# Dilated attention: far keys only with queries of the same rest of 4, and the norm row and the first four weight units at the head

## What was changed

A query at a distance over 128 from a key needs it only if the two have the same rest modulo 4. The change keeps the last two blocks of 128 keys (near) as they were, and takes all keys before them (far) by their rest r of 4: query columns are stored in the order (rest, index), each rest has 32 queries of the block and 32(i-1) far keys, and its scores are a product of their own, into 32 partitions of the bank. The scores of a unit are then 128, 256, 288, 320, 352, 384, 416 and 448 columns wide for i = 0 to 7, in place of 128(i+1), and fill 1, 2, 3, 3, 3, 3, 4 and 4 blocks to turn. The values of the far keys come as four products for each block of far keys and head, with 32 moving columns each; the values are stored to memory by rows and read back ordered by rest. The output is put in order again as it is normalised. At the head, the norm row comes as one row and is spread over the partitions by TensorE (two products with a row of ones) and copied by VectorE; there are four raw buffers for the first slab, and its four units are loaded, and split, in another order beside the first two x tiles.

```diff
@@ constants
-    dist = (q[:, None] + 896) - np.arange(1024)[None, :]
+    u, r, col = (q % 32)[:, None], (q // 32)[:, None], np.arange(448)[None, :]
+    dist = np.where(col < 192, 4 * u - 4 * col + 896, 128 + 4 * u + r - (col - 192))
...
+        def far_keys(i):
+            return 32 * (i - 1) if i else 0
+
+        def blocks(name, s):
+            i = unit(name, s)[0]
+            if name != "dil":
+                return [128 * j for j in range(i + 1)]
+            n = far_keys(i)
+            return [n + 128 * j for j in range(min(i + 1, 2))] + list(range(0, n, 128))
...
         def groups(name, s):
-            n = unit(name, s)[0] + 1
+            n = len(blocks(name, s))
             return [(j0, min(4, n - j0)) for j0 in range(0, n, 4)]
...
                         for m_ in maps_of(name):
+                        at_col = blocks(name, q)
...
-                                mk = pe.tr(Bk[b][:, 128 * j:128 * j + 128], slot(name, q, m_)[:, (j0 + j) * 128:(j0 + j + 1) * 128], ident)
+                                x = at_col[j0 + j]
+                                mk = pe.tr(Bk[b][:, 128 * j:128 * j + 128], slot(name, q, m_)[:, x:x + 128], ident)
...
+            wait_all(pe, [load["norm_in"], table["ones"]])
+            for k in range(2):
+                m = pe.mm(Bk[4 + k], ones_row, n_in_row[0:1, 512 * k:512 * k + 512], True, True)
+            m.then_inc(*mm_done("norm_in"))
...
+            def scores_dil(i, g, N):
+                n, near = far_keys(i), 128 * max(i - 1, 0)
+                half_ = lambda x, m_: x[64 * m_:64 * m_ + 64, g, :]
+                parts = [(m_, 0, slice(0, 128), slice(n, N), half_(qT2, m_)[:, 128 * i:128 * i + 128], half_(kT2, m_)[:, near:128 * i + 128], True, True)
+                         for m_ in range(2)]
+                if n:
+                    parts += [(m_, 0, slice(32 * r, 32 * r + 32), slice(0, n), half_(qT2, m_)[:, 128 * i + 32 * r:128 * i + 32 * r + 32],
+                               half_(kT2, m_)[:, r:4 * n:4], True, True) for r in range(4) for m_ in range(2)]
+                return parts
...
-                for j in range(i + 1):
+                near = min(i + 1, 2)
+                far = [(f, min(128, far_keys(i) - 128 * f)) for f in range(len(blocks("dil", q)) - near)]
+                for j in range(near):
...
+                for f, n in far:
+                    pe.wait_ge(*load["vp", f])
+                    for r in range(4):
+                        for m_ in range(2):
+                            h = 2 * g + m_
+                            pe.mm(Bk[b][64 * m_:64 * m_ + 64, 32 * r:32 * r + 32], VP[f][0:n, r, 64 * h:64 * h + 64],
+                                  p_turned("dil", q, m_)[0:n, 128 * (near + f) + 32 * r:128 * (near + f) + 32 * r + 32], False,
+                                  f == len(far) - 1 and r == 3)
...
@@ vector
-            for t in range(2):
-                scale_h(t)
+            dve.memset(ones_row, 1.0).then_inc(*table("ones"))
+            dve.wait_ge(*mm_done["norm_in"])
+            dve.copy(n_in_row, PS[:, 2048:3072]).then_inc(*table("norm_in"))
+            scale_h(0)
+            W.lo(dve, ("start", 0))
             dve_parts(dve, ("h", 0), 8, 0)
-            for j in range(3):
+            W.lo(dve, ("start", 1))
+            scale_h(1)
+            for j in (2, 3):
                 W.lo(dve, ("start", j))
...
@@ gpsimd
+            for t in range(6):
+                po.wait_ge(*out_act["v2", t])
+                store.go(po, ("v2", t), rowd[128 * t:128 * t + 128, :], V2[:, t, :])
...
@@ sync
-            get("norm_in", n_in_row, row("norm_in"))
-            W.load_until(sp, ("start", 0))
+            get("norm_in", n_in_row[0:1, :], a["norm_in"])
+            W.load_until(sp, ("start", 1))
             get(("x", 1), xr[:, 1, :], xsrc[:, 1, :])
-            W.load_until(sp, ("start", 2))
+            W.load_until(sp, ("start", 3))
...
+            for f in range(2):
+                get(("vp", f), VP[f], rowd[512 * f:512 * f + 4 * VP[f].shape[0], :].rearrange("(w r) d -> w r d", r=4))
```

More of the change, by code:

```diff
@@ L228, in start @@
         self.made = self.used = self.slot_i = self.raw_i = 0
-        self.slots, self.raw_n, self.may_grow = 6, 3, True
-        self.slot_user, self.raw_user, self.held = [None] * 6, [None] * 3, [False] * 6
+        self.slots, self.raw_n, self.may_grow = 6, 4, True
+        self.slot_user, self.raw_user, self.held = [None] * 6, [None] * 4, [False] * 6
         self.at, self.upto, self.loaded, self.extra, self.extra_raw, self.extra_place = {}, {}, 0, {}, {}, []
@@ L390, in program @@
         store = Loads([signal(f"store{i}", 16) for i in range(8)])
-        w_raw = [signal(f"w_raw{i}", 16) for i in range(3)]
+        w_raw = [signal(f"w_raw{i}", 16) for i in range(4)]
         w_hi, w_lo, w_used = signal("w_hi"), signal("w_lo"), signal("w_used")
@@ L459, in program @@
         vd3 = vd.rearrange("p (t d) -> p t d", t=8)
+        rowd = nc.dram_tensor("rows_kept", [1024, 512], F32, kind="Internal").ap()
         sgd4 = sgd.rearrange("p (c k t d) -> p c k t d", c=2, k=2, t=8)
@@ L473, in stat @@
             return st[:, columns[name]:columns[name] + n]
-        W = Weights([RAWS[:, 1024 * j:1024 * j + 1024] for j in range(3)], WR, [RR[:, 4096 + 2048 * j:6144 + 2048 * j] for j in range(2)],
+        W = Weights([RAWS[:, 1024 * j:1024 * j + 1024] for j in range(3)] + [R[:, 11264:12288]], WR, [RR[:, 4096 + 2048 * j:6144 + 2048 * j] for j in range(2)],
                     w_raw, w_hi, w_lo)
@@ L478, in program @@
         for c0 in (0, 512, 1024):
-            W.slab(w_in, c0)
+            W.slab(w_in, c0, raws=3 if c0 else 4)
         for c0 in (3264, 4288, 2752):
@@ L519, in wait_all, with pe_tokens_steps @@
                 e.wait_ge(*m)
-        def pe_tokens_steps(pe, key, n, t, us, waits, last, emptied):
+        def pe_tokens_steps(pe, key, n, t, us, waits, last, emptied, later=()):
             b = bank[key] = allb.next()
@@ L528, in pe_tokens_steps @@
             for j, (u, wh, wl) in enumerate(us):
-                pe.wait_ge(*w_lo[u])
+                wait_all(pe, [w_lo[u]] + (list(later) if j == 2 else []))
                 for k in range(2):
@@ L544, in pe_tokens_steps, with pe_tokens @@
                 yield
-        def pe_tokens(pe, key, n, t, us, waits, last, emptied):
-            for _ in pe_tokens_steps(pe, key, n, t, us, waits, last, emptied):
+        def pe_tokens(pe, key, n, t, us, waits, last, emptied, later=()):
+            for _ in pe_tokens_steps(pe, key, n, t, us, waits, last, emptied, later):
                 pass
@@ L649, in units @@
             return 16 if name == "mla" else 32
+        def far_keys(i):
[6 more added lines that the diff above has]
+            return [n + 128 * j for j in range(min(i + 1, 2))] + list(range(0, n, 128))
         def keys_of(name, s):
-            return 128 * (unit(name, s)[0] + 1)
+            i = unit(name, s)[0]
+            return far_keys(i) + min(256, 128 * (i + 1)) if name == "dil" else 128 * (i + 1)
         def groups(name, s):
-            n = unit(name, s)[0] + 1
+            n = len(blocks(name, s))
             return [(j0, min(4, n - j0)) for j0 in range(0, n, 4)]
@@ L695, in pe_attention @@
                     last = {m_: k for k, (m_, *_) in enumerate(parts)}
-                    for k, (m_, n0, n1, l_, r_, start, stop) in enumerate(parts):
+                    for k, (m_, n0, rows, cols, l_, r_, start, stop) in enumerate(parts):
                         b = score_bank(s, m_, N, n0)
                         wait_all(pe, free[b])
-                        mk = pe.mm(Bk[b][:, 0:n1 - n0], l_, r_, start, stop)
+                        mk = pe.mm(Bk[b][rows, cols], l_, r_, start, stop)
                         if k == last[m_]:
@@ L805, in program @@
         n_in_row = R[:, 10240:11264]
+        ones_row = R[0:1, 15104:15232]
         x_scaled = [R[:, 8192:9216], R[:, 9216:10240]]
@@ L857, in program @@
                    "mla": [R[:, 8192 + 1024 * j:9216 + 1024 * j] for j in range(8)],
-                   "dil": [TR[:, 1024 * j:1024 * j + 1024] for j in range(8)]}
+                   "dil": [TR[:, 512 * j:512 * j + 512] for j in range(8)]}
+        VP = [TR[0:n, o:o + 2048].rearrange("p (r d) -> p r d", r=4) for n, o in ((128, 4096), (64, 6144))]
         T1 = RAWS[:, 2048:3072]
@@ L927, in turn_rope @@
                 pe_turn(pe, key, bufs[t % 2], 4, [rot_sum[key]], allb, lambda j0: tr_act[(*key, j0)])
+            wait_all(pe, [load["norm_in"], table["ones"]])
+            for k in range(2):
+                m = pe.mm(Bk[4 + k], ones_row, n_in_row[0:1, 512 * k:512 * k + 512], True, True)
+            m.then_inc(*mm_done("norm_in"))
+            free[4] = free[5] = [table["norm_in"]]
             parts(("h", 0), x_scaled[0], 8, [scaled["h", 0]])
-            for j in range(3):
+            for j in range(4):
                 W.pump(("start", j))
@@ L935, in tensor @@
```

(58 more changed lines are left out.)

## The computation

```python
DILATED_BRANCHES = ((128, 1), (512, 4), (2048, 16))

def _dilated_branch(q, k, v, window, dilation):
    # query t attends to t, t-d, t-2d, ..., t-window (causal)
    ...
    valid = (dist >= 0) & (dist <= K) & (blk * qb + m_idx - K >= 0)
    s = jnp.where(valid, s, -jnp.inf)
    m = jnp.max(s, axis=-1)
    p = jnp.exp(s - m[..., None])
    l = jnp.sum(p, axis=-1)
    acc = jnp.einsum('bdhnqk,bdhnkc->bdhnqc', p, vb)
    ...

def _dilated_attention(q, k, v):
    outs = [_dilated_branch(qh, kh, vh, w, d) for (w, d) in DILATED_BRANCHES]
    m_all = jnp.maximum(jnp.maximum(outs[0][0], outs[1][0]), outs[2][0])
    num = sum(jnp.exp(m - m_all)[..., None] * acc for (m, l, acc) in outs)
    den = sum(jnp.exp(m - m_all) * l for (m, l, acc) in outs)
    return num / den[..., None]
```

## The kernel as it stood

| | before |
|---|---|
| median of three executions | 2575.45 us (2575.31 to 2576.91) |
| profiled execution, its own time | 2574.85 us |
| its span | 2573.1 us |
| TensorE (PE) busy | 2433.1 us, 95% |
| VectorE (DVE) busy | 1031.8 us, 40% |
| ScalarE (ACT) busy | 804.9 us, 31% |
| chain of waits that ended last | PE 86%, DVE 5%, ACT 3%, issue 2%, DMA 2% |
| mean granted TensorE clock | 0.973 of full |

### Profiler output for the unedited kernel

One profiled execution on the slowest core, in us unless ns is written; L12 is line 12 of the kernel. 1 busy time (PEld: TensorE's weight loads), 2 busy tenths in 40 slices (PEclk: granted clock), 3 DMA queues, 4 the chain that ended last, 5 costly groups with the idle time before them and its releaser, 6 DMA issues.

```text
span 2573.1 us, 40153 instructions
## 1 busy us (share of the span) xinstructions
PE 2433.1 (95%) x17336; PEld 1920.8 (75%) x17336; DVE 1031.8 (40%) x1812; ACT 804.9 (31%) x1487; POOL 283.6 (11%) x307
## 2 busy tenths in 40 slices
PE   7899989999999999898899999989899999999998
PEld 6777668987466468786677878877678888888886
DVE  6224542121143225304534544664733434344444
ACT  4124442222232213315534534442522122221212
POOL 1200002120101110000000010220311000000003
PEclk9999999999999999999989999999999999999999
DMA  4110111123001332300011130002411111111103
GB/s 159 33 49 29 54 50 66 55 69 116 22 1 64 133 115 82 81 24 1 1 36 66 33 116 13 17 24 96 134 58 50 49 50 49 50 49 45 54 25 131
DMA packets 112960, 151.10 MB, mean 59 GB/s; under 512 B 13808, under 2 KB 74352, under 8 KB 112656
## 3 DMA queue, kind: packets, MB, share of 16 engines
q1 hardware_dynamic: 105488, 121.79, 14.9%
q0 software_dynamic: 7296, 26.74, 2.7%
HBM read 121.25 MB, written 27.26 MB: 58 GB/s over the span
## 4 chain that ended last, share of the span: by engine, by line
PE 86%; DVE 5%; ACT 3%; issue 2%; DMA 2%; POOL 1%; SPq 0%; DVEq 0%; ACTq 0%; POOLq 0%
PE PS L101 81%; PE PS L104 5%; DVE R L71 1%; DVE Wr L63 1%; ACT Wr L97 1%; DVE W L63 1%; DMA RAWS<-w_in 1%; ACT W L97 1%; DVE Ar L63 0%; ACT PS L98 0%; DMA C<-c_invf 0%; ACT C L97 0%; DVE R L63 0%; DVE A L63 0%; POOL R L63 0%
## 5 line engine op out<-in xcount | busy, mean ns | idle before, releaser
L101 PE MATMUL PS<-Wr,Ar 128*128 128x512 f32 (+2 forms) x2976 | 700.6, 392 | 8.2 <-DVE Wr L63 4.4
L101 PEld LDWEIGHTS PS<-Wr,Ar 128*128 128x128 f32 x2976 | 551.3, 192 | 125.6 <-ACT C L97 9.5
L101 PE MATMUL PS<-Ar,Wr 128*128 128x512 f32 (+1 forms) x2592 | 609.6, 396 | 3.6 <-DVE Ar L63 3.6
L101 PEld LDWEIGHTS PS<-Ar,Wr 128*128 128x128 f32 (+1 forms) x2592 | 493.7, 191 | 109.9 <-DVE Ar L63 3.8
L101 PE MATMUL PS<-Wr,Rr 128*128 128x512 f32 x1536 | 350.6, 389 | 0.0
L63 DVE TENSOR_TENSOR Wr<-RAWS,Wr 128x1024 fp32r<-128x1024 f32 (+2 forms) x148 | 176.9, 1204 | 407.6 <-ACT Wr L97 406.2
L101 PEld LDWEIGHTS PS<-Wr,Rr 128*128 128x128 f32 x1536 | 288.3, 188 | 59.9
L97 ACT ACTIVATE Wr<-RAWS 128x1024 fp32r<-128x1024 f32 (+2 forms) x148 | 152.1, 1038 | 413.8 <-PE PS L101 347.4
L63 DVE TENSOR_TENSOR R<-PS,R 128x512 f32<-128x512 f32 x240 | 160.9, 689 | 135.5 <-PE PS L101 135.5
L97 ACT ACTIVATE R<-PS 128x512 f32<-128x512 f32 (+3 forms) x128 | 69.9, 556 | 392.2 <-PE PS L101 221.0
L101 PE MATMUL PS<-W,R 128*64 128x128 f32 (+2 forms) x1088 | 168.0, 342 | 7.2 <-DVE W L82 5.1
(11 more groups left out here) (133 smaller groups left out, 2013.3 us busy)
## 6 DMA issues: line engine op xcount, KB each, us to landing
RAWS<-w_in SPq DMA_DIRECT2D x36, 512.0 KB, 4.5
RAWS<-w_ffn_up SPq DMA_DIRECT2D x32, 512.0 KB, 4.1
RAWS<-w_ffn_down SPq DMA_DIRECT2D x32, 512.0 KB, 3.5
RAWS<-w_in_first SPq DMA_DIRECT2D x25, 512.0 KB, 4.0
weights_kept<-C POOLq DMA_DIRECT2D x32, 256.0 KB, 2.3
RAWS<-w_out SPq DMA_DIRECT2D x16, 512.0 KB, 5.4
C<-weights_kept SPq DMA_DIRECT2D x32, 256.0 KB, 2.6
x_kept<-R POOLq DMA_DIRECT2D x16, 512.0 KB, 2.9
```

The lines of the kernel that those rows point to most:

```text
L101: return self.e.matmul(out, l, r, start=start, stop=stop) if self.e else self.none
```

## Timing with the edit

New time over old: 0.9911, so faster.

| | before | after |
|---|---|---|
| median | 2576.18 us (4 runs, 2575.31 to 2581.36) | 2555.32 us (4 runs, 2549.76 to 2559.59) |
| ratio to before, 95% interval | | 0.9911 (0.9891 to 0.993) |
| profiled execution, its own time / span | 2574.85 / 2573.1 us | 2553.52 / 2551.7 us |
| PE busy | 2433.1 us | 2417.1 us |
| DVE busy / ACT busy | 1031.8 / 804.9 us | 1009.8 / 784.3 us |

The last line is read from the starts of the same two instructions in both traces: 1175.07 and 1318.77 us before, 1173.87 and 1294.20 us after. The stretch between them is called the stage here; it is 23.4 us shorter. Ahead of it the changed kernel was 1.2 us in the lead; behind it the lead, read from VectorE's last 810 instructions, which are the same in both, went up and down between 28 and 22 us, and at the last of them it was 21.8 us.

A forecast was written before the change was run, and what follows sets the result against it. The prediction took TensorE to set the pace in the dilated attention, with VectorE and ScalarE far from full. From 2575.5 us it took 19 for the attention and 6 for the head: 2550 us, range 2537 to 2563.

The forecast's parts named there:

- 104 fewer turns at 0.14 us, and 11 us of waits for banks: Dilated attention: turns fall from 288 to 184, 14 us less; waits on ScalarE and partly VectorE go, counted as 11 us.
- The scores give 2 us: Dilated attention: full scores cost 36 us; near ones that stay cost 15, 384 far instructions at 0.05 us take 19.
- If 32 columns cost as much as 128, the values give back 11 us: Dilated attention: value instructions grow from 576 to 752 at 0.062 us each, a loss of 11 us.
- The strongest way to the other side: Dilated attention: small tiles don't overlap, 896 far instructions at 0.14 us take 125 us, time near 2620 us; chance of slower 0.04.
- about 75 us that go: Dilated attention: the time saved, set against 125 us for far instructions if small tiles don't overlap.
- Both waits at the head go, the first product starts earlier, 6 us: Head: VectorE's 1.71 us for the norm row and TensorE's 3.74 us for the fourth weight unit go; 6 us net.
- its 16 to 20: Dilated attention stage: total gain of about 16 to 20 us, most in i = 4 to 7, while i = 2 loses.

## Afterwards

### Why the prediction was right, and which terms were off

The kernel went from 2576.18 to 2555.32 us, 20.9 us less; forecast were 25 us less, 2550 us. The main cause is in the dilated attention, where TensorE sets the pace: its turns, with what they wait for, fell from 51.7 to 28.3 us. With the turns alone cut to four blocks for a head, and every product left in, the kernel took 0.9916 of the time before (0.9901 to 0.9931), close to the 0.9911 (0.9891 to 0.993) of the whole change. The two are close partly because the whole change also lost 7 us to a late load; with that load put first it took 0.9875 (0.9855 to 0.9895), and the turns' 18.2 us are 60% of the 30.3 us that the attention's stage then gained. With the attention's part alone, the program's head as before, the kernel took 0.9910 (0.9893 to 0.9928).

- "104 fewer turns at 0.14 us, and 11 us of waits for banks": 25 us were forecast, 23.4 measured, 13.9 of them turns and 9.5 waits in and behind them. This step was right: over the whole stage PE's waits on the copies of turned blocks fell from 14.1 us (9.0 on ScalarE, 5.1 on VectorE) to 3.2. It was also right that the gain lies in the long units: of 28.9 us, 28.5 came with i = 4 to 7, and i = 2 lost 0.9.
- "The scores give 2 us": they gave 6.6 (39.1 to 32.5 us). The direction was right and the size too small: the 0.05 us of a far instruction was an estimate without a row. Their price is the step of the keys: side by side in place of every fourth, with the weight unit first in both, the scores took 28.4 us and not 32.4.
- "If 32 columns cost as much as 128, the values give back 11 us": they gave back 0.1 (32.7 to 32.8 us), though there are 752 instructions for 576. This is the term of the attention that was most mis-sized: 32 far instructions start within 1.12 us, 0.035 us each, not 0.062. The strongest way to the other side, small products that do not overlap, did not come: 64 score products of 32 queries kept PE busy for 3.6 us, 16 of 128 queries in their place for 3.4. (The "about 75 us that go" on that way add up to 67 from the terms given: 21 of scores, 21 of values, 14 of turns, 11 of waits.)
- Not in the prediction: the DMA queue. The ordered values' loads wait for the last key product, a weight unit is queued behind them, and ScalarE stands for it, then VectorE, then TensorE for 8.02 us in place of 2.16. With the weight unit loaded first the stage took 113.4 us, not 120.3 (143.7 before the change). So 28.9 us won in the units became 23.4 us of the stage.
- "Both waits at the head go, the first product starts earlier, 6 us": this step failed. With the head's part alone the kernel took 1.0005 (0.9996 to 1.0015) of the time before. TensorE's wait for the fourth weight unit (3.74 us) went, but others took its place. The norm row, spread by TensorE and copied, let VectorE scale the first tile at 9.54 us, not 8.99. The second tile's turns, which stand ahead of the first product, waited 4.78 us for VectorE in place of 2.61, so that the first product started at 19.25 us, not 17.34. And the third tile's turns, after a new wait of 2.48 us for VectorE's scaling, started at 28.95 us, hardly earlier than before (29.52). When one wait is taken away, the next one decides what that is worth.

That the sum came so near is in part luck, for its errors cancelled: the forecast had 11 and 5 us too little gain in values and scores, against a wait of 6 us that it did not foresee and 6 us at the head that did not come. Its own terms for the attention also add up to 16 us (14 + 11 + 2 - 11), the low end of its 16 to 20, while the sum went on with 19.

Left open: after the attention the profiled execution gave back 2.8 us of its lead, where the instructions are the same. Runs of the changed kernel lie 9.8 us apart, and behind the stage the profiled executions of the attention's part alone and of the weight unit first won 4 to 6 us more, while that of the head's part alone lost 3.9. This was not traced further, and so differences of a few us between whole times say less than the stage does.

### What to carry to other kernels

When a softmax turns its blocks on the matmul engine, count the turns and the banks that they go through before the products: skipping blocks paid 23 us there and here only 7 us in the products. Price a small tile by the start-to-start time of a like sequence, and its moving operand by its step, not by the length of one instruction. A load that is put into a queue with a wait of its own delays what stands behind it, as here the weight unit (8.02 us of TensorE): look at what is next in that queue, and put it first.

### What the runs showed of the hardware that was not expected

The step of the moving operand made float32 matmuls longer. Reading every fourth key, 192 columns lasted 509 ns (32 partitions out) and 505 ns (128 partitions out); side by side they lasted 335 ns. Between 32 and 192 columns the step of 4 cost 284 ns more (225 to 509 ns), the neighbours 132 ns (203 to 335 ns): 1.8 against 0.8 ns a column. The Trainium skill, page "SBUF — State Buffer", section "Door 1: The DMA port swizzle (why `[64,N]` ≈ `[32,N]`)", says that consecutive accesses to one 16-byte line run at full bandwidth, if a line is hit at least twice, and that each access that crosses to a new line pays a penalty. Every fourth float32 is on a new line each time, and this case's runs agree, with 509 ns against 335.

Products into different quarters of a bank's partitions ran beside each other: 64 of them, of 192 columns and 32 queries each, kept PE busy for 3.6 us, and 16 of 192 columns and 128 queries for 3.4 us. The Trainium skill, page "TensorE: Matmul & The Clock Gate", section "Part 3: Packing small matmuls — row/col tiling", says that matmuls on different tiles of the array can run concurrently; the 3.6 us beside 3.4 us for a quarter of the instructions agree.
